# Summing two tiles of squares on VectorE, and two weight blocks in halves, in an eight-core decoder step

## The chip, the cores and the metric

The kernel runs on one Trainium2 chip, as one program on 8 of its cores. Each core has TensorE (PE), VectorE (DVE), ScalarE (ACT), GpSimd (POOL) and SyncE (SP), each with an instruction queue of its own, and they meet only at semaphores. The metric is the device time in microseconds of the slowest core, as the median of several runs. The profile is one execution, read on its slowest core.

## The reference, cut to what matters

One inference step of a two-layer hybrid decoder: a Mamba-2 mixer, an MLP, a chunked gating mixer, another MLP. The part that the first edit touches is the grouped RMS norm after the scan of the Mamba-2 mixer. There are 8 groups of 256 channels:

```python
y = y.reshape(b, l, D_INNER) * jax.nn.silu(z)
yg = y.astype(jnp.float32).reshape(b, l, SSD_GROUPS, D_INNER // SSD_GROUPS)
yg = yg * lax.rsqrt(jnp.mean(yg * yg, axis=-1, keepdims=True) + RMS_EPS)
...
def squared_relu_mlp(h, w_up, w_down):
    a = jax.nn.relu(h @ w_up)
    return (a * a) @ w_down
```

Every mixer and MLP ends in a product with a weight matrix and a residual addition; a last RMS norm with the gain `norm_final_g` closes the step.

## The kernel before

Each core computes 128 tokens (a chunk of the prompt, or two sampled tokens), and for the first mixer the tokens before them too. All weights stream from HBM as 120 blocks of 128 x 2048 float32 (1 MB), in the order of their use. The products keep their precision by a split: ScalarE rounds each block to a high part (`w_hi`, L1049) and VectorE subtracts it from the raw block (`w_lo`, L1326, the low part); three products (high-high, high-low, low-high, `three`, L608) replace one. There are 3 buffers of high and low parts (a fourth from block 31 on) and 7 of raw blocks, later 11. The SyncE queue loads block after block (L500), and waits until the block that held the buffer before has been split.

The order of the work is written out by hand, engine by engine; `prepare(b)` on ScalarE and VectorE splits all blocks up to b that are still to be split. `HALVED` lists blocks whose subtraction VectorE makes in two halves, so that TensorE can begin on the first.

*The first mixer* runs over 8 groups g. TensorE projects the units 0 (B), 1 (C), 2 and 3 (x) and 4 (z) of group g, and between them does the scan of group g - 1 in steps: `scan_1` after unit 0, `scan_2` after unit 2, `scan_3` after unit 3. The sum of squares of group g - 2, `scan_4(g - 2)`, stands between unit 0 of group g and `scan_1(g - 1)`. It is a product with a matrix of ones, which sums over the 128 partitions. A group has 256 channels, two tiles of 128, so there are two products that accumulate in one bank. ScalarE makes the squares at the end of its loop g - 1 (`y_squares`, L1140, into `y_sq`) and later takes the root (`y_root`, L1144). At the end of VectorE's loop g - 1 two weight blocks are prepared one after the other; loop g begins with `taps(g, 0)`, whose first instruction is L1405.

*The last stretch of the mixer* (after the loop) does group 7 and the output product. *The first MLP* (blocks 32 to 63) has eight column chunks c: two blocks "up", then two blocks "down" of the chunk before. Block 36 is the first "down" block. It needs the activations turned to features: ScalarE's high part (L1229) and VectorE's low part (`a_low`, L1616).

*The last MLP* ends with the blocks 118 and 119. `accumulate_last` takes them in the order half, block, tile: all of the first 512 columns, then all of the second, so that VectorE can add the first half to x while TensorE does the second. Then come, for each half, the addition to x (L1595), the gain (L1602) and the square on ScalarE (L1303), with L1307 between the two squares, and a common root, reciprocal and scaling.

Of the kernel before, what the change touches and what calls it, by code (L numbers as in the profile page):

```python
# [155 lines left out]

POOL_LOWS = (B_MLP0 + 1, B_CM + 1, B_MLP1 + 1)

HALVED = (o_block(2, 1), B_MLP0, B_MLP0 + 2)


def program(nc):
# [25 lines left out]
    with ctx:  # L188
# [148 lines left out]
        def aT(src, c):  # L337
# [3 lines left out]
        w_landed = [sem(f"w_landed{i}") for i in range(RAWS + len(EXTRA))]  # L341
        hi_done, lo_done, pool_lo_done, w_used = sem("hi_done"), sem("lo_done"), sem("pool_lo_done"), sem("w_used")
        half_low = sem("half_low")
        first_landed, first_done = sem("first_landed"), sem("first_done")

        x_landed = [sem(f"x_landed{c}") for c in range(NC)]
# [20 lines left out]
        m_done, ce_done, mask_done = sem("m_done"), sem("ce_done"), sem("mask_done")  # L367
        st_mm, hprev_done, st_mul, st_add, st_stored = (
            sem("st_mm"), sem("hprev_done"), sem("st_mul"), sem("st_add"), [sem("st_stored0"), sem("st_stored1")])
        y_mm, y1_done, yz_done, ysq_done, rms_mm = sem("y_mm"), sem("y1_done"), sem("yz_done"), sem("ysq_done"), sem("rms_mm")  # L370
        yroot_done, yr_done, yn_done, yhi_done, ylo_done = (
            sem("yroot_done"), sem("yr_done"), sem("yn_done"), sem("yhi_done"), sem("ylo_done"))
# [96 lines left out]
        @block.sync  # L469
        def _(sp):  # L470
            for c in range(NC):
                dst = x[:, :] if c == NC - 1 else x_early[:, c, :]
                if c == NC - 1:
                    sp.dma_start(feat[:, :], feat_in).then_inc(feat_landed, 16)
                sp.dma_start(dst, x_in[c * CH:(c + 1) * CH, :]).then_inc(x_landed[c], 16)

            sp.dma_start(raw(0)[:, 0:HB // 2], w_in_blocks[0, :, 0:HB // 2]).then_inc(w_landed[0], 16)
            sp.dma_start(w_dt[:, :, :], w_dt_in).then_inc(dtw_landed, 16)
            sp.dma_start(raw(0)[:, HB // 2:], w_in_blocks[0, :, HB // 2:]).then_inc(first_landed, 16)
            sp.dma_start(raw(1), w_in_blocks[1]).then_inc(w_landed[1], 16)  # L480
            for dst, src in ((mask[:, :], mask_in), (tokmask[:, 0, :], tokmask_in), (sel[:, 0, :], sel_in), (cstate[:, :, :, :], cstate_in),
                             (rows[:, 0, :], rows_in[0].partition_broadcast(P)), (cnext[:, :, :, :], cnext_in)):
                sp.dma_start(dst, src).then_inc(const_landed, 16)  # L483
            for b in range(2, BLOCKS):
                slot, before = raw_slot(b)
                if before is not None:
                    sp.wait_ge(hi_done, highs(before))
                    low_made(sp, before)
                    if before == 0:
                        sp.wait_ge(first_done, 2)  # L490
                elif slot == RAWS + 1:

                    sp.wait_ge(yz_done, GROUPS - 1)
                elif slot == RAWS + 2:

                    sp.wait_ge(y1_done, 2 * GROUPS)
                elif slot == RAWS + 3:

                    sp.wait_ge(y_mm, GROUPS)
                sp.dma_start(raw(b), w_in_blocks[b]).then_inc(w_landed[slot], 16)  # L500
            sp.dma_start(gfin[:, 0, :], gfin_in[0].partition_broadcast(P)).then_inc(gfin_landed, 16)
            for half in range(2):
                sp.wait_ge(y_done[half], 1)
                sp.dma_start(y_out[:, half * 512:(half + 1) * 512], y_tile[:, 0, half * 512:(half + 1) * 512])\
                  .then_inc(y_stored, 16)
            sp.wait_ge(y_stored, 32)
# [97 lines left out]
        def _(pe):  # L604
# [169 lines left out]

            def scan_4(g):

                pe.wait_ge(ysq_done, g + 1)
                if g < GROUPS - 2:
                    pe.wait_ge(z_done, g + 2)
                else:  # L780
                    pe.wait_ge(tap_done, 3 * 4 * GROUPS)
                    pe.wait_ge(yroot_done, g)
                for i in range(2):
                    mm = pe.matmul(rms_at(g), ones[:, :], y_sq[:, i, :], start=i == 0, stop=i == 1)  # L784
                mm.then_inc(rms_mm, 1)

            def accumulate(b, left, tile, first=False):

                block_ready(b)
                w = weights(b, 2)  # L790
                for k in range(2):
                    for half in range(2):
                        mm = three(ps[:, ACC + half, :], [t[:, tile + k, :] for t in left],
                                   [p[:, k, half * 512:(half + 1) * 512] for p in w], first and k == 0, False)
                mm.then_inc(w_used, 1)

            def accumulate_last(b, left, tile, norm):

# [122 lines left out]

            def down_last(b, j, norm):
                pe.wait_ge(a_lo_done, j + 1)
                accumulate_last(b, (aT(h_hi, j), aT(h_lo, j)), 0, norm)

            def mlp(base, n, j0):
# [106 lines left out]
        def _(act_e):  # L1033
            split = [0]

            def prepare(end):

                for b in range(split[0], min(end + 1, BLOCKS)):
                    if b == WHOLE:
                        continue  # L1040
                    landed(act_e, b)
                    before = split_buffer(b)[1]
                    if before is not None:
                        used(act_e, before)
                    elif b == SPARE:

                        act_e.wait_ge(unit_done, 5 * GROUPS)
                    cols = slice(0, HB // 2 if b == 0 else HB)
                    nc.scalar.activation(high(b)[:, cols], raw(b)[:, cols], ACT.Copy).then_inc(hi_done, 1)  # L1049
                split[0] = max(split[0], end + 1)  # L1050
# [265 lines left out]
        def _(dve):  # L1316
            split = [0]

            def prepare(end):

                for b in range(split[0], min(end + 1, BLOCKS)):
                    if b in POOL_LOWS or b == WHOLE:
                        continue
                    dve.wait_ge(hi_done, highs(b))
                    cols = slice(0, HB // 2 if b == 0 else HB)
                    nc.vector.tensor_tensor(low(b)[:, cols], raw(b)[:, cols], high(b)[:, cols].bitcast(F32),  # L1326
                                            ALU.subtract).then_inc(lo_done, 1)
                split[0] = max(split[0], end + 1)
# [182 lines left out]
            def add_out(g):  # L1511
# [6 lines left out]
                part = x[:, half * 512:(half + 1) * 512]  # L1518
                nc.vector.tensor_tensor(part, part, ps[:, unit_bank(g, "o"), :], ALU.add).then_inc(o_added, 1)

            for g in range(GROUPS):
                taps(g, 0)
                if g:
                    scan_inputs(g - 1)
# [32 lines left out]
                    prepare_next()  # L1557


            prepare(o_block(3, 1))  # L1560
            scan_inputs(GROUPS - 1)
            norm_y(GROUPS - 2)
# [20 lines left out]
            def add_products(n, last):  # L1583

                prepare(last + 1)
                for half in range(2):
                    if n == 0:
                        dve.wait_ge(o_done, W_OUT - 1 + half)
                        dve.wait_ge(o_added, 3 - half)
                    elif half == 0:  # L1590
                        dve.wait_ge(acc_half, n)
                    else:
                        used(dve, last)
                    part = x[:, half * 512:(half + 1) * 512]
                    nc.vector.tensor_tensor(part, part, ps[:, ACC + half, :], ALU.add).then_inc(x_added, 1)  # L1595
                    if n < 3:
                        low_features(n, half)
                    else:
                        cols = slice(half * 512, (half + 1) * 512)
                        dve.wait_ge(x_added, 2 * n + half + 1)  # L1600
                        dve.wait_ge(gfin_landed, 16)
                        nc.vector.tensor_tensor(y_tile[:, 0, cols], x[:, cols], gfin[:, 0, cols], ALU.mult).then_inc(gained, 1)  # L1602

            def norm(n, third):
                if n == 0:
# [13 lines left out]
            def mlp(base, n, j0):  # L1619
                norm(n, base + 2)  # L1620
                for c in range(FC):
                    if c:
                        prepare(place(MLP_ORDER, base, "up", c, 0) + (AHEAD if c > 2 and n == 0 else 2))
                        a_low(j0 + c - 1)
                    if n == 0 and c == 1:

                        dve.wait_ge(b_hi_done, 1)
                        nc.vector.tensor_tensor(b_lo.bitcast(F32R), b_cols, b_hi, ALU.subtract).then_inc(b_lo_done, 1)
                    prepare(place(MLP_ORDER, base, "up", c, 1) + (AHEAD if c else 2))
                    if n == 0 and c == 1:  # L1630
                        states(GROUPS - 1)
                prepare(place(MLP_ORDER, base, "down", FC - 2, 0) + 2)
                a_low(j0 + FC - 1)
# [178 lines left out]
```

## Time and profile before

| | us |
|---|---|
| runs (three), median | 542.22 (540.02 to 542.96) |
| profiled execution | 541.35 |
| span of its slowest core (core 5) | 539.6 |
| spans of all cores | 536.9 to 539.6 |
| TensorE busy | 519.0 (96%) |
| VectorE busy | 446.9 (83%) |
| ScalarE busy | 395.4 (73%) |
| moved from and to HBM | 134.97 MB, mean 250 GB/s |

Busy time is an average over stages, and the stages have different limits. A TensorE that is listed as busy is not at its peak, since its products overlap and their ends are modelled. An engine's idle time is listed before the instruction that ends it, with the instruction that released it.

### The profile page before, as it was taken

How to read it: one execution, taken by the hardware profiler on the slowest of the kernel's cores; microseconds unless marked ns; L12 is line 12 of the kernel's file. 1: busy time of each engine (PE TensorE's matmuls, PEld its weight loads, DVE VectorE, ACT ScalarE, POOL GpSimd, SP SyncE). 2: the span in 40 equal slices, each digit the busy share in tenths (PEclk: the TensorE clock that was granted, in tenths of full speed). 3: DMA queues.
4: the chain of work that ended last, by engine and by line, in shares of the span. 5: the costliest groups of instructions: out<-in, count | busy, mean ns of one | idle time of the engine just before them, and what ended most of it. 6: DMA issues, size and time to landing. Idle time of an engine off the chain costs nothing.

```text
span 539.6 us, 7224 instructions; the slowest of 8 cores (536.9 to 539.6 us)
## 1 busy us (share of the span) xinstructions
PE 519.0 (96%) x2700; PEld 432.8 (80%) x2700; DVE 446.9 (83%) x559; ACT 395.4 (73%) x454; POOL 58.0 (11%) x68
## 2 busy tenths in 40 slices
PE   3999999999999999999999999999999999999995
PEld 3778888888888888988668888887788887888873
DVE  2658889898989988889779888878899869888884
ACT  5657658575747586668698887879997689688872
POOL 2301201010101020201125000030000030000000
PEclk9989999999999999999999999999999999999998
DMA  8896434353545364618896999999999999999961
GB/s 207 309 338 220 155 118 157 117 157 118 155 160 193 109 197 183 222 71 278 256 341 233 312 335 344 338 341 341 336 338 338 346 347 336 347 326 343 349 258 39
DMA packets 21507, 134.97 MB, mean 250 GB/s; under 512 B 3072, under 2 KB 3904, under 8 KB 6240
## 3 DMA queue, kind: packets, MB, share of 16 engines
q1 hardware_dynamic: 19584, 129.53, 71.3%
q0 software_dynamic: 1888, 4.98, 2.9%
q8 instruction: 22, 0.36, 0.3%
q14 instruction: 13, 0.11, 0.1%
HBM read 131.65 MB, written 2.79 MB: 249 GB/s over the span
## 4 chain that ended last, share of the span: by engine, by line
PE 78%; ACT 8%; DMA 6%; issue 3%; DVE 2%; SPq 2%; ACTq 0%
PE ps L608 64%; DMA w_raw<-w_blocks 6%; ACT w_hi L1049 3%; PE ps L740 2%; PE ps L712 2%; DVE w_lo L1326 2%; PE ps L749 2%; ACT h L1049 2%; PE ps L915 1%; PE ps L768 1%; PE ps L771 1%; SPq L483 1%; PE ps L784 1%; PE ps L730 1%; PE ps L714 1%
## 5 line engine op out<-in xcount | busy, mean ns | idle before, releaser
L1326 DVE TENSOR_TENSOR w_lo<-w_raw,w_hi 128x2048 fp32r<-128x2048 f32 (+1 forms) x81 | 183.2, 2280 | 33.2 <-ACT w_hi L1049 32.6
L608 PE MATMUL ps<-w_hi,h 128*128 128x512 f32 (+1 forms) x656 | 198.1, 376 | 3.0 <-DVE h L1616 1.5
L1049 ACT ACTIVATE w_hi<-w_raw 128x2048 fp32r<-128x2048 f32 (+1 forms) x83 | 156.4, 1897 | 9.5 <-DMA w_raw<-w_blocks 5.7
L608 PEld LDWEIGHTS ps<-w_hi,h 128*128 128x128 f32 x656 | 119.6, 188 | 26.2 <-DVE h L1616 2.4
L608 PE MATMUL ps<-w_lo,h 128*128 128x512 f32 (+1 forms) x328 | 121.1, 369 | 0.0
L608 PE MATMUL ps<-h,w_hi 128*128 128x512 f32 x368 | 116.1, 397 | 0.0
L608 PEld LDWEIGHTS ps<-h,w_hi 128*128 128x128 f32 x368 | 68.8, 190 | 13.7
L608 PE MATMUL ps<-h,w_lo 128*128 128x512 f32 x184 | 72.4, 393 | 0.0
L608 PEld LDWEIGHTS ps<-w_lo,h 128*128 128x128 f32 x328 | 61.9, 189 | 9.4
L608 PE MATMUL ps<-h 128*128 128x512 f32 x264 | 64.6, 392 | 0.1
L608 PEld LDWEIGHTS ps<-h 128*128 128x128 f32 x264 | 49.3, 188 | 11.2 <-issue 0.5
L1414 DVE SCALAR_TENSOR_TENSOR arena<-ps,feat_sb,arena 128x511 f32<-128x511 f32 (+2 forms) x72 | 53.7, 746 | 1.7
L1326 DVE TENSOR_TENSOR h<-w_raw,h 128x2048 fp32r<-128x2048 f32 x18 | 41.1, 2286 | 2.2 <-ACT h L1049 2.2
L608 PEld LDWEIGHTS ps<-h,w_lo 128*128 128x128 f32 x184 | 34.9, 190 | 7.5
L1049 ACT ACTIVATE h<-w_raw 128x2048 fp32r<-128x2048 f32 x20 | 38.2, 1908 | 0.6 <-PE ps L608 0.4
L1108 ACT ACTIVATE arena<-ps,feat_sb 128x512 f32<-128x512 f32 x24 | 18.6, 777 | 22.3 <-PE ps L608 22.3
L1229 ACT ACTIVATE h<-ps 128x512 fp32r<-128x512 f32 x20 | 12.0, 599 | 26.0 <-PE ps L915 26.0
L1326 DVE TENSOR_TENSOR w_lo<-arena,w_hi 128x2048 fp32r<-128x2048 f32 x11 | 25.0, 2288 | 5.1 <-ACT w_hi L1049 5.1
L1049 ACT ACTIVATE w_hi<-arena 128x2048 fp32r<-128x2048 f32 x13 | 24.7, 1909 | 1.9 <-PE ps L608 1.9
L1182 ACT ACTIVATE arena<-ps 128x256 f32<-128x256 f32 x8 | 3.1, 384 | 26.6 <-PE ps L608 26.6
L556 POOL DMA_DIRECT2D arena<-hstate x8 | 4.6, 576 | 131.7 <-DVE arena L1470 131.7
L1616 DVE TENSOR_TENSOR h<-ps,h 128x512 fp32r<-128x512 f32 x20 | 13.7, 687 | 4.0 <-ACT h L1229 4.0
(223 smaller groups left out, 679.3 us busy)
## 6 DMA issues: line engine op xcount, KB each, us to landing
w_raw<-w_blocks SPq DMA_DIRECT2D x102, 1024.0 KB, 15.8
arena<-w_blocks SPq DMA_DIRECT2D x17, 1024.0 KB, 14.2
arena<-hstate POOLq DMA_DIRECT2D x8, 256.0 KB, 3.0
st_out<-arena POOLq DMA_DIRECT2D x8, 256.0 KB, 3.0
arena<-x_in SPq DMA_DIRECT2D x3, 512.0 KB, 5.5
w_raw<-w_blocks SPq DMA_DIRECT2D x2, 512.0 KB, 11.5
x<-x_in SPq DMA_DIRECT2D x1, 512.0 KB, 8.4
arena<-wmix POOLq DMA_DIRECT2D x1, 512.0 KB, 10.7
```

Of the source, the lines that this page charges most:

```text
L483: sp.dma_start(dst, src).then_inc(const_landed, 16)
L608: mm = pe.matmul(out, left[a], right[b], start=first and n == 0, stop=last and n == 2)
L712: pe.matmul(ps[:, bank, 0:2 * (TS - t0)].rearrange("p (a t) -> p a t", a=2), w[0][:, k, P:2 * P], h[:, :, k, t0:TS], start=k == 0, stop=False)
L714: mm = pe.matmul(ps[:, bank, 0:TS - t0], w[1][:, k, P:2 * P], h[:, 0, k, t0:TS], start=False, stop=k == KT - 1)
L740: mm = pe.transpose(ps[:, bank, c * CH:(c + 1) * CH], a[:, n, c * CH:(c + 1) * CH], ident[:, :])
L749: pe.matmul(ps[:, B_BTR, GD:2 * GD], b_tok[:, c, :], xdt[:, c, :], start=c == 0, stop=c == NC - 2)
L1049: nc.scalar.activation(high(b)[:, cols], raw(b)[:, cols], ACT.Copy).then_inc(hi_done, 1)
L1108: nc.scalar.activation(act_tile(g, i), src, ACT.Identity, bias=feat[:, c0 + 4:c0 + 5], scale=feat[:, c0 + 3:c0 + 4]).then_inc(tap0_done, 1)
L1229: nc.scalar.activation(aT(h_hi, j), ps[:, turned(j), :].rearrange("p (k t) -> p k t", t=CH), ACT.Copy)\
L1326: nc.vector.tensor_tensor(low(b)[:, cols], raw(b)[:, cols], high(b)[:, cols].bitcast(F32), ALU.subtract).then_inc(lo_done, 1)
L1414: nc.vector.scalar_tensor_tensor(out=dst, in0=src, scalar=feat[:, c0 + tap:c0 + tap + 1], in1=dst, op0=ALU.mult, op1=ALU.add).then_inc(tap ...
L1616: nc.vector.tensor_tensor(aT(h_lo, j), ps[:, turned(j), :].rearrange("p (k t) -> p k t", t=CH), aT(h_hi, j).bitcast(F32), ALU.subtract).th ...
```

## The change

1. For groups 0 to 6 VectorE adds the second tile of squares onto the first, and TensorE makes one product instead of two, waiting for the addition (`y_summed`) instead of the squares. Group 7 stays as it was. The addition stands at the head of VectorE's loop, and for group 6 after the loop.
2. Block 36 joins `HALVED`: VectorE makes the first half of its low part, then `a_low(0)`, then the second half, and `accumulate` waits for the halves one at a time.
3. The last block is loaded, rounded and subtracted in two halves. `accumulate_end` takes the last two blocks in the order block, tile, half. The two additions to x come first, the two gains after both.

```diff
-HALVED = (o_block(2, 1), B_MLP0, B_MLP0 + 2)
+HALVED = (o_block(2, 1), B_MLP0, B_MLP0 + 2, B_MLP0 + 4)
...
-                sp.dma_start(raw(b), w_in_blocks[b]).then_inc(w_landed[slot], 16)
+                if b == BLOCKS - 1:
+                    sp.dma_start(raw(b)[:, 0:HB // 2], w_in_blocks[b, :, 0:HB // 2]).then_inc(last_landed, 16)
+                    sp.dma_start(raw(b)[:, HB // 2:], w_in_blocks[b, :, HB // 2:]).then_inc(w_landed[slot], 16)
+                else:
+                    sp.dma_start(raw(b), w_in_blocks[b]).then_inc(w_landed[slot], 16)
...
             def scan_4(g):
-                pe.wait_ge(ysq_done, g + 1)
+                if g < GROUPS - 1:
+                    pe.wait_ge(y_summed, g + 1)
+                else:
+                    pe.wait_ge(ysq_done, g + 1)
...
-                for i in range(2):
-                    mm = pe.matmul(rms_at(g), ones[:, :], y_sq[:, i, :], start=i == 0, stop=i == 1)
+                last = 0 if g < GROUPS - 1 else 1
+                for i in range(last + 1):
+                    mm = pe.matmul(rms_at(g), ones[:, :], y_sq[:, i, :], start=i == 0, stop=i == last)
...
             def accumulate(b, left, tile, first=False):
-                block_ready(b)
+                if b not in HALVED:
+                    block_ready(b)
                 w = weights(b, 2)
                 for k in range(2):
+                    if b in HALVED:
+                        tile_ready(b, 2 * k)
...
+            def accumulate_end(b, left):
+                for j in range(2):
+                    w = weights(b + j, 2)
+                    for k in range(2):
+                        if j == 0 and k == 0 or j == 1 and k == 1:
+                            block_ready(b + j)
+                        elif j:
+                            pe.wait_ge(last_low, 1)
+                        for half in range(2):
+                            mm = three(ps[:, ACC + half, :], [t[:, 2 * j + k, :] for t in left],
+                                       [p[:, k, half * 512:(half + 1) * 512] for p in w], False, j == 1 and k == 1)
+                            if j == 1 and k == 1 and half == 0:
+                                mm.then_inc(acc_half, 1)
+                    mm.then_inc(w_used, 1)
...
+                    if b == BLOCKS - 1:
+                        act_e.wait_ge(last_landed, 16)
+                        used(act_e, before)
+                        nc.scalar.activation(high(b)[:, 0:HB // 2], raw(b)[:, 0:HB // 2], ACT.Copy).then_inc(last_high, 1)
+                        landed(act_e, b)
+                        nc.scalar.activation(high(b)[:, HB // 2:], raw(b)[:, HB // 2:], ACT.Copy).then_inc(hi_done, 1)
+                        continue
...
+                    if b == BLOCKS - 1:
+                        dve.wait_ge(last_high, 1)
+                        nc.vector.tensor_tensor(low(b)[:, 0:HB // 2], raw(b)[:, 0:HB // 2], high(b)[:, 0:HB // 2].bitcast(F32),
+                                                ALU.subtract).then_inc(last_low, 1)
+                        dve.wait_ge(hi_done, highs(b))
+                        nc.vector.tensor_tensor(low(b)[:, HB // 2:], raw(b)[:, HB // 2:], high(b)[:, HB // 2:].bitcast(F32),
+                                                ALU.subtract).then_inc(lo_done, 1)
+                        continue
...
+            def sum_squares(g):
+                dve.wait_ge(ysq_done, g + 1)
+                nc.vector.tensor_tensor(y_sq[:, 0, :], y_sq[:, 0, :], y_sq[:, 1, :], ALU.add).then_inc(y_summed, 1)
+
             for g in range(GROUPS):
+                if g > 1:
+                    sum_squares(g - 2)
                 taps(g, 0)
...
+            prepare(o_block(2, 0))
+            sum_squares(GROUPS - 2)
             prepare(o_block(3, 1))
             scan_inputs(GROUPS - 1)
...
-                    else:
-                        cols = slice(half * 512, (half + 1) * 512)
-                        dve.wait_ge(x_added, 2 * n + half + 1)
...
+                for half in range(2 if n == 3 else 0):
+                    cols = slice(half * 512, (half + 1) * 512)
+                    dve.wait_ge(x_added, 2 * n + half + 1)
+                    dve.wait_ge(gfin_landed, 16)
+                    nc.vector.tensor_tensor(y_tile[:, 0, cols], x[:, cols], gfin[:, 0, cols], ALU.mult).then_inc(gained, 1)
...
-                    if c:
+                    if c == 1 and n == 0:
+                        prepare(base + 3)
+                        prepare_half(base + 4, 0)
+                        a_low(0)
+                        prepare_half(base + 4, 1)
+                    elif c:
```

## Rows read from the trace of the kernel before

**Rows 1.** Stretches: from:to length, busy (instructions) of PE, PEld, DVE, ACT, POOL, PEclk, DMA share, GB/s.

```profile
108.00:135.00 27.00, 27.00 (x167) 23.50 (x166) 23.91 (x45) 18.20 (x26) 3.16 (x4) 1.00 0.43 137
283.00:300.00 17.00, 16.98 (x77) 14.06 (x78) 16.96 (x11) 15.23 (x12) 8.42 (x11) 1.00 0.72 256
300.00:372.00 72.00, 71.99 (x332) 59.08 (x331) 59.32 (x42) 58.11 (x52) 5.92 (x2) 1.00 1.00 335
```

**Rows 2.** Waits of the SyncE queue: total us, times, longest.

```profile
SPq L446 <- DVE w_lo L1326: 360.6, 80, 15.4
```

**Rows 3.** Timeline near the end, ScalarE: start, us, engine, line, operands, [idle before <-releaser].

```profile
520.53 1.92 ACT L1049 ACTIVATE h<-w_raw 128x2048 fp32r<-128x2048 f32 x1 [0.19 <-DMA w_raw<-w_blocks]
```

**Rows 4.** Timeline of TensorE in loop 2: the two products of squares, and what follows.

```profile
80.95 0.61 PE L784 MATMUL ps<-arena,ones 128*128 128x128 f32 x4
81.32 0.48 PE L730 MATMUL ps<-yT_hi,ones 128*128 128x512 f32 x1
```

**Rows 5.** Timeline of VectorE across the same place.

```profile
77.90 4.61 DVE L1326 TENSOR_TENSOR w_lo<-w_raw,w_hi 128x2048 fp32r<-128x2048 f32 x2 [1.18 <-ACT w_hi L1049]
82.43 0.16 DVE L1405 TENSOR_TENSOR conv_rows<-ps,arena 128x6 f32<-128x6 f32 x1
```

**Rows 6.** Timeline of VectorE in loop 3, its scan inputs.

```profile
113.97 0.28 DVE L1440 TENSOR_TENSOR arena<-ps,mask_sb 128x128 f32<-128x128 f32 x1
114.17 0.41 DVE L1442 TENSOR_TENSOR arena<-arena 128x256 f32<-128x256 f32 x1
```

**Rows 7.** Timeline of VectorE around block 36.

```profile
280.07 2.29 DVE L1326 TENSOR_TENSOR w_lo<-arena,w_hi 128x2048 fp32r<-128x2048 f32 x1 [1.38 <-ACT w_hi L1049]
282.28 0.68 DVE L1616 TENSOR_TENSOR h<-ps,h 128x512 fp32r<-128x512 f32 x1
...
283.00 2.28 DVE L1326 TENSOR_TENSOR w_lo<-w_raw,w_hi 128x2048 fp32r<-128x2048 f32 x1
```

**Rows 8.** Timeline of TensorE, 256 to 300 us.

```profile
261.81 0.71 PE L784 MATMUL ps<-arena,ones 128*128 128x128 f32 x4 [0.30 <-ACT arena L1140]
...
283.02 0.50 PE L608 MATMUL ps<-w_hi,h 128*128 128x512 f32 x1 [1.28 <-DVE h L1616]
```

**Rows 9.** Timeline of ScalarE in loop 1: the SiLU of the z unit.

```profile
75.68 0.38 ACT L1182 ACTIVATE arena<-ps 128x256 f32<-128x256 f32 x1 [3.41 <-PE ps L608]
```

**Rows 10.** Timeline of TensorE in loop 7: the products of squares.

```profile
224.89 0.61 PE L784 MATMUL ps<-arena,ones 128*128 128x128 f32 x4
```

**Rows 11.** Timeline of VectorE in loop 7: the first instruction of `taps(7, 0)`.

```profile
226.36 0.16 DVE L1405 TENSOR_TENSOR conv_rows<-ps,arena 128x6 f32<-128x6 f32 x1
```

**Rows 12.** Timeline of all engines after the loop.

```profile
247.75 4.49 DVE L1326 TENSOR_TENSOR w_lo<-w_raw,w_hi 128x2048 fp32r<-128x2048 f32 x2
...
249.33 0.61 PE L784 MATMUL ps<-arena,ones 128*128 128x128 f32 x4
...
251.97 0.60 ACT L1126 ACTIVATE arena<-ps 128x512 f32<-128x512 f32 x1 [0.49 <-PE ps L741]
```

**Rows 13.** Timeline of all engines at the end.

```profile
526.99 1.52 PE L608 MATMUL ps<-h 128*128 128x512 f32 x6
...
529.22 0.50 PE L608 MATMUL ps<-w_hi,h 128*128 128x512 f32 x1 [0.70 <-DVE w_lo L1326]
...
531.62 0.63 ACT L1303 ACTIVATE arena<-x 128x512 f32<-128x512 f32 x1 [4.70 <-DVE x L1595]
...
532.38 0.30 ACT L1307 ACTIVATE ss<-ss,eps 128x1 f32<-128x1 f32 x1
...
533.22 0.39 PE L608 MATMUL ps<-w_hi,h 128*128 128x512 f32 x1
...
534.43 0.63 ACT L1303 ACTIVATE arena<-x 128x512 f32<-128x512 f32 x1 [1.75 <-DVE x L1595]
```

**Rows 14.** One stretch near the start, columns as in rows 1.

```profile
32.00:44.00 12.00, 12.00 (x50) 9.82 (x49) 8.79 (x31) 6.65 (x11) 2.03 (x2) 0.87 1.01 335
```

**Rows 15.** Timeline of TensorE near the start.

```profile
30.03 1.08 PE L652 MATMUL ps<-arena 64*128 64x32 f32 x8 [0.99 <-ACT arena L1076]
```

More of the change, by code:

```diff
@@ L343, in program @@
         half_low = sem("half_low")
+        last_landed, last_high, last_low = sem("last_landed"), sem("last_high"), sem("last_low")
         first_landed, first_done = sem("first_landed"), sem("first_done")
@@ L369, in program @@
             sem("st_mm"), sem("hprev_done"), sem("st_mul"), sem("st_add"), [sem("st_stored0"), sem("st_stored1")])
+        y_summed = sem("y_summed")
         y_mm, y1_done, yz_done, ysq_done, rms_mm = sem("y_mm"), sem("y1_done"), sem("yz_done"), sem("ysq_done"), sem("rms_mm")
@@ L923, in down_last @@
                 pe.wait_ge(a_lo_done, j + 1)
+                if norm == 3:
+                    accumulate_end(b, (aT(h_hi, j), aT(h_lo, j)))
+                    return
                 accumulate_last(b, (aT(h_hi, j), aT(h_lo, j)), 0, norm)
@@ L1040, in prepare @@
                         continue
+                    before = split_buffer(b)[1]
+                    if b == BLOCKS - 1:
[5 more added lines that the diff above has]
+                        continue
                     landed(act_e, b)
-                    before = split_buffer(b)[1]
                     if before is not None:
@@ L1597, in add_products @@
                         low_features(n, half)
-                    else:
-                        cols = slice(half * 512, (half + 1) * 512)
-                        dve.wait_ge(x_added, 2 * n + half + 1)
-                        dve.wait_ge(gfin_landed, 16)
-                        nc.vector.tensor_tensor(y_tile[:, 0, cols], x[:, cols], gfin[:, 0, cols], ALU.mult).then_inc(gained, 1)
+                for half in range(2 if n == 3 else 0):
[3 more added lines that the diff above has]
+                    nc.vector.tensor_tensor(y_tile[:, 0, cols], x[:, cols], gfin[:, 0, cols], ALU.mult).then_inc(gained, 1)
             def norm(n, third):
```

## The prediction

> **What bounds the kernel now.** I read the busy time by stage first, then who waits for whom, then the order of instructions around each edit. In the first 250 us (eight groups of the state-space mixer) TensorE is busy for every microsecond of a stretch while the DMA engines are at 0.43 [rows 1]: what delays TensorE there delays the kernel. The transfers do not run ahead, because the SyncE queue waits for buffers that VectorE's subtractions release [rows 2]. From about 283 us to 300 us VectorE has no free time (16.96 of 17.00 us), and from 300 to 372 us the DMA engines are at 1.00 [rows 1]. Near the end one split on ScalarE (row at 520.53) is released by a transfer's landing [rows 3]; after it TensorE sets the pace again.
>
> **Part 1, the squares.** For groups 0 to 6 the change drops one of the two products in `scan_4` and adds a VectorE addition that TensorE waits for. The gain: four passes take from 80.95 to the next line's start at 81.32, 0.37 us [rows 4], so two passes fewer give 0.18 us a group.
>
> The cost is decided by the place in VectorE's queue. `sum_squares(g - 2)` stands at the head of loop g, behind the two weight subtractions that close loop g - 1. TensorE reaches `scan_4(g - 2)` right after `project(g, 0)`. In loop 2 the two subtractions start at 77.90, and VectorE takes its next instruction, the L1405 of `taps(2, 0)`, at 82.43 [rows 5]; TensorE started the product of squares at 80.95 [rows 4]. So the product now waits for an addition that cannot start before 82.43. The squares themselves are not late; ScalarE makes them while VectorE is still on its second subtraction.
>
> The addition does not occur in the trace. The nearest row is a 128x128 `TENSOR_TENSOR`, L1440, with one operand in PSUM: 0.28 us. Bounds: the tiny L1405 at 0.16 below, the 128x256 L1442 with all operands in SBUF, 0.41, above [rows 5, 6]. I take 0.28, the same size. The signal from VectorE to TensorE takes 0.06 us: L1616 ends at 282.28 + 0.68 = 282.96 and TensorE starts at 283.02 [rows 7, 8]. After a wait the first product takes 0.10 us longer: the four passes read 0.71 at 261.81, against 0.61 in flow [rows 4, 8].
>
> - TensorE starts the product at 82.43 + 0.28 + 0.06 = 82.77.
> - What follows it starts 0.10 + 0.37 - 0.18 = 0.29 later, at 83.06, instead of 81.32. That is 1.7 us late, the dropped product already counted.
>
> Queued behind the wait on TensorE are `scan_1(g - 1)`, the next projections and `scan_2`; ScalarE's exponentials and VectorE's scan inputs of that loop wait for `scan_1`. All of it moves, and none of it catches up, because the two subtractions are anchored to TensorE: they follow ScalarE's splits, and these follow its SiLU of the z unit, which waits for TensorE (75.68, idle 3.41 [rows 9]). Whatever moves TensorE's z unit moves the subtractions by the same amount, and so the wait returns in the next loop. The pattern stands six times (loops 2 to 7): VectorE's next instruction comes 82.43 - 80.95 = 1.48 us after the product's start in the first and 226.36 - 224.89 = 1.47 us in the last [rows 4, 5, 10, 11]. Six times 1.7 is **10.2 us**. With the bounds of the addition and without the restart cost it is 1.5 to 1.9 each, 9.0 to 11.4 in all. VectorE's own 0.28 us per loop is hidden: it moves `taps(g, 0)`, whose results TensorE wants later, and TensorE is 1.7 us later by then.
>
> The seventh addition (group 6) stands between two subtractions after the loop; `prepare(o_block(2, 0))` before it adds no work, since the loop has already prepared that block. The pair starts at 247.75 and takes 4.49, 2.2 to the second's start; so the addition runs at 249.95 to 250.23 and TensorE starts the product at 250.29 instead of 249.33, less 0.18, plus 0.10: **+0.9 us**. It is passed on: ScalarE's scan exponentials at 251.97 wait for the `scan_1` behind it [rows 12]. Bounds 0.5 to 1.1. Group 7 keeps two products.
>
> **Part 2, block 36 in two pieces.** TensorE is idle 1.28 us before 283.02, waiting for L1616, which stands behind the whole subtraction of block 36 (280.07, 2.29) [rows 7, 8]. With half of it (1.15) ahead, L1616 ends about 1.1 us earlier and TensorE starts at about 281.9. But VectorE's work is the same, and the next block's subtraction (283.00, 2.28) starts 0.1 later if anything. TensorE's twelve products of block 36 (0.228 each, see part 3) are through at 284.7 and then wait for block 37, ready at 283.00 + 0.1 + 2.28 = 285.4; before, it began block 37 at 283.02 + 12 x 0.228 = 285.76. What is left is 0.3 to 0.4 us, and the stretch behind it is VectorE's (16.96 of 17.00) and then the transfers' (1.00) [rows 1], to which it gives nothing. On the other side, block 36's second half ends later than the whole did (281.90 + 1.15 = 283.05 against 282.36), by 0.7 us, and with it comes the release of its buffer. I take **0**, between -1.15 and +0.7.
>
> **Part 3, the last block.** Before, TensorE does six products from 526.99 (1.52), is idle 0.70 and does 18 more from 529.22; the last starts at 533.22 [rows 13]. That is 0.228 us apiece. In the new order twelve products need only block 118, and the 13th starts at 526.99 + 12 x 0.228 = 529.73; block 119, usable at 529.22 even in one piece and earlier in halves, keeps nothing waiting: 24 products from 526.99, the last starting at 532.23, 1.0 us earlier. The two halves of the accumulator now end 3 products apart, so ScalarE becomes the bound. Before, the sixth product after the restart started at 530.46 and the first square at 531.62, 1.16 later; its L1307 ended at 532.38 + 0.30 = 532.68. Now the 21st product starts at 531.55, the first square at 532.71, and L1307 ends at 533.77; the second square, at 534.43 before, starts at 533.80. Gain **0.6 us**, bounds 0.3 to 1.0. The two gain multiplications moved behind both additions run on VectorE meanwhile. The halved transfer is hidden: ScalarE reaches block 119 after waiting for the landing of 118 [rows 3], and more pieces of its own work lie between. On SyncE one more issue now stands ahead of the transfer of the final gain, which is wanted only after both additions.
>
> **Sum.** 10.2 + 0.9 + 0 - 0.6 = +10.5 us. The profiled execution took 541.35 (span 539.6 and 1.75 around it), so 551.85; the median of the runs, 542.22, lies 0.87 above it, and the forecast for a median is **552.7 us**. All lower bounds together: 9.0 + 0.5 - 1.15 - 1.0 = +7.4 (549.6); all upper: 11.4 + 1.1 + 0.7 - 0.3 = +12.9 (555.1). About 0.5% is what a measurement of this kernel can tell from no change.
>
> **Rivals.**
> *The addition is covered (faster).* If VectorE were through with its second subtraction 1.8 us earlier in each loop, before 80.6 in loop 2, TensorE would not wait and only the gains stay: 7 x 0.18 = 1.3, block 36 up to 1.15, the end 0.6, together 3.0: 539.2. For it: VectorE has idle time in each loop (1.18 before the subtractions [rows 5]). Against: that idle is a wait for ScalarE, and no edit moves it. 5 in 100.
> *The second half gives the delay back.* From 300 us the transfers are the bound, so a delay ahead of them costs nothing if they start no later. For: 1.00 DMA share, a landing on the path [rows 1, 3]. Against: in the first half they wait for buffers, which the subtractions release [rows 2], and these move with TensorE. All given back: 542.22 - 0.6 = 541.6; half: 547. 7 in 100, 4 of it within 0.5% of before.
> *The clock falls after each wait.* After a gap of 0.99 us and small products (L652) at 30 us, the granted clock averaged 0.87 from 32 to 44 us [rows 14, 15], stretches at 1.2 instead of 2.4 GHz: 12 x 0.13 = 1.6 us lost. Six such falls add 9.4: 562. Against: the gap of 1.28 us before 283.02 [rows 8] is followed by a clock of 1.00 [rows 1]; but the new gap is longer, about 1.6 us as the profile lists idle time (1.8 less the tail of the product before). 8 in 100. The Trainium skill ("TensorE: Matmul & The Clock Gate", Part 1: The HAM clock gate) has the throttled state as the default, which activity releases; by that rule each new wait is a chance of a fall, and the time would be between 553 and 562. The row at 30 us agrees with it, the gap before 283.02 does not show a fall.
>
> **Numbers.** The forecast has 80 in 100. Slower by over 0.5%: 80 + 8 + 3 (half given back) = 91; within 0.5%: 4; faster: 5. The likeliest case's own range is 549.6 to 555.1; with the runs' own spread (540.02 to 542.96) and part of the neighbouring cases I give 547.0 to 558.0, which leaves out the covered addition, the full give-back and the six falls.
>
> **What would show it.** Right: TensorE idle about 1.6 us before the product of squares in six loops, released by VectorE; groups 1.7 us longer from group 1's projections on; VectorE's addition at 0.28 directly behind the second subtraction; a wait on TensorE for block 37 where there was one for L1616; no idle of TensorE between the first and the last product of the last two blocks. Wrong: the addition ahead of a subtraction, an idle below 1 us, an end of the kernel that hangs on unchanged landing times at the end, or a granted clock under 1.00 inside the loops.

## The result, and the profile after

The changed kernel takes 552.55 us in the median of four runs (550.88 to 553.86), the kernel before 541.97 beside it: a ratio of 1.0192, interval 1.0173 to 1.0212, or +10.6 us. The forecast was 552.7 us, from +10.5. Medians of times and of cores, given below, are taken from undisturbed runs alone, as the ratios are.

The line numbers have moved: the product of squares is L794 now (L784 before), the addition L1570, the whole subtraction L1373 (L1326), the first instruction of `taps` L1452 (L1405). First the waits of TensorE on the slowest core of the profiled execution (total us, times, longest); before, the only wait for squares was ScalarE's 0.30 [rows 8].

```profile
PE ps L794 <- DVE arena L1570: 10.8, 7, 1.7
...
PE ps L944 <- ACT arena L1292: 2.1, 1, 2.1
```

Seven new waits of at most 1.7 us, released by the addition. Next VectorE and then TensorE in loop 2 (timeline of the changed kernel; the places of rows 4 and 5), and the product of squares in later loops and after the loop:

```profile
76.34 4.62 DVE L1373 TENSOR_TENSOR w_lo<-w_raw,w_hi 128x2048 fp32r<-128x2048 f32 x2 [1.18 <-ACT w_hi L1088]
80.87 0.28 DVE L1570 TENSOR_TENSOR arena<-arena 128x128 f32<-128x128 f32 x1
81.07 0.15 DVE L1452 TENSOR_TENSOR conv_rows<-ps,arena 128x6 f32<-128x6 f32 x1
...
79.16 0.39 PE L614 MATMUL ps<-h,w_lo 128*128 128x512 f32 x1
81.21 0.49 PE L794 MATMUL ps<-arena,ones 128*128 128x128 f32 x2 [1.67 <-DVE arena L1570]
81.45 0.48 PE L736 MATMUL ps<-yT_hi,ones 128*128 128x512 f32 x1
...
110.06 0.49 PE L794 MATMUL ps<-arena,ones 128*128 128x128 f32 x2 [1.66 <-DVE arena L1570]
...
233.61 0.49 PE L794 MATMUL ps<-arena,ones 128*128 128x128 f32 x2 [1.66 <-DVE arena L1570]
...
258.54 0.28 DVE L1570 TENSOR_TENSOR arena<-arena 128x128 f32<-128x128 f32 x1
...
258.88 0.49 PE L794 MATMUL ps<-arena,ones 128*128 128x128 f32 x2 [0.80 <-DVE arena L1570]
```

Read the first three rows together: VectorE is never idle between the two subtractions and the addition, and TensorE starts 81.21 - 80.87 = 0.34 after the addition does. From loop 2 to loop 7 five loops take 233.61 - 81.21 = 152.40 us, where they took 224.89 - 80.95 = 143.94 before [rows 4, 10]: 1.69 more each. From 80 to 262 us TensorE is idle for 182.00 - 171.69 = 10.3 us; between two waits it is as busy as before, and its granted clock is 1.00 (first two stretches below, columns as in rows 1):

```profile
80.00:262.00 182.00, 171.69 (x1030) 147.41 (x1031) 156.21 (x279) 116.72 (x163) 19.48 (x25) 1.00 0.45 149
110.00:137.00 27.00, 26.95 (x164) 23.34 (x164) 22.52 (x45) 16.70 (x25) 3.16 (x4) 1.00 0.37 133
294.00:312.00 18.00, 17.48 (x80) 14.14 (x79) 17.97 (x11) 15.56 (x12) 8.42 (x11) 1.00 0.81 271
...
536.00:539.50 3.50, 3.50 (x10) 2.68 (x10) 3.05 (x3) 2.14 (x4) 0.00 (x0) 0.52 0.02 5
```

The second row begins as the wait that ends at 110.06 is nearly over and closes before the next one, so it shows the work between two waits (26.95 of 27 us); the first row holds the waits.

Block 36 in the changed kernel, VectorE and then TensorE (the places of rows 7 and 8):

```profile
289.50 1.23 DVE L1381 TENSOR_TENSOR w_lo<-arena,w_hi 128x1024 fp32r<-128x1024 f32 x1 [1.38 <-ACT w_hi L1088]
290.64 0.68 DVE L1671 TENSOR_TENSOR h<-ps,h 128x512 fp32r<-128x512 f32 x1
291.24 1.21 DVE L1381 TENSOR_TENSOR w_lo<-arena,w_hi 128x1024 fp32r<-128x1024 f32 x1
...
292.49 2.28 DVE L1373 TENSOR_TENSOR w_lo<-w_raw,w_hi 128x2048 fp32r<-128x2048 f32 x1
...
291.38 0.50 PE L614 MATMUL ps<-w_hi,h 128*128 128x512 f32 x1 [0.19 <-DVE h L1671]
...
294.92 0.47 PE L614 MATMUL ps<-w_hi,h 128*128 128x512 f32 x1 [0.53 <-DVE w_lo L1373]
```

The wait for L1671 shrank from 1.28 to 0.19 and another of 0.53, for block 37's subtraction, has come up behind it. From 294 us on VectorE has 17.97 of 18.00 us (third row above).

The end of the changed kernel on the slowest core, all engines (the places of rows 3 and 13):

```profile
531.66 1.91 ACT L1088 ACTIVATE h<-w_raw 128x2048 fp32r<-128x2048 f32 x1 [0.90 <-DMA w_raw<-w_blocks]
...
534.87 0.66 PE L944 MATMUL ps<-ident,arena 128*128 128x128 f32 x4 [2.05 <-ACT arena L1292]
535.28 0.48 PE L614 MATMUL ps<-w_hi,h 128*128 128x512 f32 x1
...
545.41 0.63 ACT L1342 ACTIVATE arena<-x 128x512 f32<-128x512 f32 x1 [7.27 <-DVE x L1650]
...
546.16 0.29 ACT L1346 ACTIVATE ss<-ss,eps 128x1 f32<-128x1 f32 x1
546.49 0.63 ACT L1342 ACTIVATE arena<-x 128x512 f32<-128x512 f32 x1
```

No product after 535.28 waits, and the second square follows L1346 directly (546.16 + 0.29 = 546.45). But on this core a transfer lands late (0.90 at 531.66, and five more such waits of ScalarE from 507 us on), TensorE stands idle for 2.05 us, and its granted clock averages 0.52 from 536.0 to 539.5 (fourth stretch above). Core 0, at 546.7 us instead of 551.6, has no such wait after 300 us.

Stages by marks that both kernels have (starts of the first and last product of squares, of the first and last transposes in the MLPs, and of the first product for the second mixer's norm; medians over the cores, us):

| | before | after |
|---|---|---|
| start to first product of squares | 78.55 | 80.25 |
| to last product of squares | 181.3 | 190.5 |
| to first transposes (first MLP) | 16.1 | 16.1 |
| to the second mixer's norm | 93.9 | 93.7 |
| to last transposes (last MLP) | 151.6 (all cores 151.5 to 152.3) | 151.5 to 152.3 on five cores; 152.9 to 154.0 on three |
| to the end | 15.5 | 14.8 |

### The profile page after: what moved, and what is told of

Same layout as the page of the kernel before. It is cut to its first block, busy times and chain, and to the rows that moved or that the text cites. A ratio compares the mean times of both kernels' runs of the same rounds, so it can differ in the third digit from the quotient of the medians.

```text
span 551.6 us, 7207 instructions; the slowest of 8 cores (546.5 to 551.6 us)
## 1 busy us (share of the span) xinstructions
PE 520.1 (94%) x2686; PEld 431.2 (78%) x2686; DVE 449.1 (81%) x568; ACT 396.4 (72%) x455; POOL 58.0 (11%) x68
## 4 chain that ended last, share of the span: by engine, by line
PE 71%; ACT 12%; DVE 8%; DMA 5%; issue 3%; SPq 0%; ACTq 0%
PE ps L614 55%; ACT w_hi L1088 6%; DVE w_lo L1373 5%; DMA w_raw<-w_blocks 4%; PE ps L718 2%; PE ps L746 2%; PE ps L755 2%; DMA x<-x_in 2%; ACT h L1088 1%; PE ps L944 1%; PE ps L774 1%; PE ps L777 1%; PE ps L794 1%; PE ps L720 1%; PE ps L736 1%
## 5 line engine op out<-in xcount | busy, mean ns | idle before, releaser
L1373 DVE TENSOR_TENSOR w_lo<-w_raw,w_hi 128x2048 fp32r<-128x2048 f32 (+1 forms) x80 | 181.1, 2279 | 30.3 <-ACT w_hi L1088 30.0
L1088 ACT ACTIVATE w_hi<-w_raw 128x2048 fp32r<-128x2048 f32 (+1 forms) x82 | 154.5, 1896 | 8.4 <-DMA w_raw<-w_blocks 4.7
L614 PE MATMUL ps<-h,w_hi 128*128 128x512 f32 x368 | 114.9, 393 | 0.0
L1373 DVE TENSOR_TENSOR h<-w_raw,h 128x2048 fp32r<-128x2048 f32 x18 | 41.1, 2285 | 3.1 <-ACT h L1088 3.1
L1373 DVE TENSOR_TENSOR w_lo<-arena,w_hi 128x2048 fp32r<-128x2048 f32 x10 | 22.7, 2286 | 3.3 <-ACT w_hi L1088 3.3
L524 POOL TENSOR_TENSOR yT_hi<-mask_sb,arena 128x512 fp32r<-128x512 f32 x8 | 9.3, 1157 | 76.6 <-PE ps L747 59.4
## 6 DMA issues: line engine op xcount, KB each, us to landing
arena<-wmix POOLq DMA_DIRECT2D x1, 512.0 KB, 10.3
```

The costliest lines, as they stand in the source:

```text
L524: nc.gpsimd.tensor_tensor(a_masked[i], mask[:, :].unsqueeze(1).broadcast_to([P, HPG, CH]), a_parts[:, i, HPG * g:HPG * g + HPG].unsqueeze( ...
L614: mm = pe.matmul(out, left[a], right[b], start=first and n == 0, stop=last and n == 2)
```

## The experiments

Two measures are used. The time is that of the slowest core. Beside it stand the span of the median core, and how far the slowest core lies above it (medians over the runs). Times in one block of the table were taken on one chip. The ratios are worked out from the runs, not from the two medians, and differ from their quotient by up to 0.24%.

| kernel | us | ratio to before, 95% | median core | slowest above it |
|---|---|---|---|---|
| before | 539.71 | | 537.2 | 0.9 |
| squares_only | 551.37 | 1.0207 (1.0180 to 1.0233) | 548.1 | 0.9 |
| without_squares | 539.19 | 0.9985 (0.9971 to 0.9999) | 536.3 | 1.1 |
| wait_only | 551.49 | 1.0217 (1.0185 to 1.0248) | 548.7 | 1.1 |
| early_addition | 540.09 | 0.9983 (0.9965 to 1.0002) | 535.8 | 2.1 |
| *second chip:* before | 541.04 | | 537.3 | 2.1 |
| block36_only | 540.94 | 1.0001 (0.9988 to 1.0015) | 537.3 | 2.0 |
| end_order_only | 540.47 | 0.9992 (0.9976 to 1.0008) | 536.7 | 1.9 |
| early_six | 540.33 | 0.9979 (0.9956 to 1.0003) | 535.3 | 3.0 |
| early_six_swap | 537.60 | 0.9948 (0.9928 to 0.9968) | 535.1 | 0.8 |
| *third chip:* before | 539.89 | | 537.2 | 0.9 |
| before_swap | 539.52 | 0.9992 (0.9982 to 1.0002) | 537.2 | 0.7 |
| after_swap | 550.14 | 1.0186 (1.0165 to 1.0207) | 547.3 | 1.1 |
| *fourth chip:* before | 539.64 | | 537.2 | 0.8 |
| after_beside_swap | 552.15 | 1.0233 (1.0201 to 1.0264) | 547.5 | 3.0 |
| after_swap_again | 550.26 | 1.0193 (1.0171 to 1.0216) | 547.3 | 1.3 |

**Each part alone.** squares_only is the kernel before with edit 1, without_squares the changed kernel without it.

```diff
             def scan_4(g):
-                pe.wait_ge(ysq_done, g + 1)
+                if g < GROUPS - 1:
+                    pe.wait_ge(y_summed, g + 1)
...
+                if g > 1:
+                    sum_squares(g - 2)
                 taps(g, 0)
```

> The squares' part alone, on the kernel before. If the addition's late place is the cause: +11 us on the kernel before (six waits of 1.7 us net, and 0.9 for the seventh), TensorE idle 10 to 11 us ahead of the product of squares, loops 28.85 us instead of 27.15. If the loss sits in another part of the change or in their interplay: under +5 us.

> The two other parts alone (block 36 in pieces, last block in pieces, new order at the end), on the kernel before. The prediction's sum gives -0.6 us (bounds -2.1 to +0.4); by the traces, which show 0.2 us less in the first MLP and 0.7 us less at the end, -0.9 us. If these parts bring on the late transfers near the end that some cores show, the stretch from the second mixer to the last transposes is 1 to 2.5 us longer on several cores and the time is not below that of the kernel before.

Measured: +11.7 and -0.5 us by the medians; on the median core, +10.9 and -0.9. The squares account for the whole loss, and the other two edits for a small gain, which only just clears the interval (0.9971 to 0.9999).

**Addition or place.** wait_only keeps both products and has VectorE copy one element per partition at the place of the addition, with the same signal to TensorE; the addition is left out.

```diff
+            def sum_squares(g):
+                dve.wait_ge(ysq_done, g + 1)
+                nc.vector.tensor_copy(ss[:, 15:16], eps[:, 0:1]).then_inc(y_summed, 1)
```

> Both products of squares stay and VectorE adds nothing: at the place of the addition stands a copy of one element per partition, after the same wait for the squares, and TensorE waits for it. If the place in VectorE's queue is the price: TensorE is as late as with the addition (0.12 us earlier by the smaller instruction, 0.18 later by the second product), so +11 us, 10.5 to 11.5. If the addition's own time or the single product is the price: under +3 us.

Measured: 551.49, +11.8 by the medians, and +11.5 on the median core, the upper end of what was expected. In its timeline (loop 2, VectorE, then TensorE) the copy costs 0.15 and the wait is still there:

```profile
76.35 4.62 DVE L1331 TENSOR_TENSOR w_lo<-w_raw,w_hi 128x2048 fp32r<-128x2048 f32 x2 [1.18 <-ACT w_hi L1054]
80.88 0.15 DVE L1528 COPY ss<-eps 128x1 f32<-128x1 f32 x1
...
81.08 0.71 PE L789 MATMUL ps<-arena,ones 128*128 128x128 f32 x4 [1.53 <-DVE ss L1528]
81.55 0.48 PE L731 MATMUL ps<-yT_hi,ones 128*128 128x512 f32 x1
```

So the price is that of the place in the queue. An instruction of half the length there costs what the addition costs, and a little more: TensorE starts 0.14 us earlier (0.20 after the copy's start, where it was 0.34), and with the second product its next line comes 0.47 after that start instead of 81.45 - 81.21 = 0.24.

**The same addition earlier.** early_addition is the changed kernel with ScalarE's squares ahead of its second split, and the addition between VectorE's two subtractions.

```diff
+                if g:
+                    y_squares(g - 1)
...
-                if g > 1:
-                    sum_squares(g - 2)
                 taps(g, 0)
...
+                if g:
+                    sum_squares(g - 1)
```

> The whole change, but VectorE adds between its two subtractions at the end of the loop, and ScalarE makes the squares ahead of its second split instead of behind it. If the place is the price: the addition is through at about 80.5 in the time of the kernel before, ahead of TensorE's 80.95, no wait for it in the loops; 7 x 0.18 = 1.3 us gained there, with the other parts -2.2 us on the kernel before (bounds -3.0 to -1.0). If any dependence of TensorE on VectorE at this point costs, or the moved squares delay ScalarE's second split and so the weights: slower than the kernel before.

Measured: 540.09 beside 539.71: no gain that the interval can tell from none, where 2.2 us were expected. The timeline of its VectorE in loop 2 shows the addition between the two subtractions:

```profile
77.74 0.29 DVE L1570 TENSOR_TENSOR arena<-arena 128x128 f32<-128x128 f32 x1
78.16 2.29 DVE L1373 TENSOR_TENSOR w_lo<-w_raw,w_hi 128x2048 fp32r<-128x2048 f32 x1
80.37 0.15 DVE L1452 TENSOR_TENSOR conv_rows<-ps,arena 128x6 f32<-128x6 f32 x1
```

Its waits on TensorE (total us, times, longest) hold the addition once, for group 6 after the loop, where there were seven:

```profile
PE ps L794 <- DVE arena L1570: 0.8, 1, 0.8
```

The median core gained 1.4 us (537.2 to 535.8), but the slowest core lies 2.1 above it instead of 0.9, and that took most of the gain back. The expectation had no term for this. Of what the median core is short of 2.2, group 6's wait is the larger part: without it, in early_six below, the median core gains 2.0.

**The small edits alone.** block36_only is the kernel before with block 36 in `HALVED`; end_order_only has the new order of the last two blocks, with block 119 in one piece.

> The part on block 36 alone, on the kernel before. Prediction: 0 us, since TensorE's earlier start turns into a wait for block 37. By the traces, 0.2 us less in the first MLP. If the shorter wait were worth itself: -1.15 us. If the later release of block 36's buffer counts (the transfers behind it), the stretch before the last transposes is longer on some cores, and the slowest core up to 0.7 us later.

> Only the new order of the last two blocks and of the gains, on the kernel before; block 119 is loaded, rounded and subtracted in one piece. Prediction: -0.6 us, as with the halves, since the 13th product comes at 529.73 and block 119 is ready at 529.22: the order alone gives the gain. If the halves give it: 0 us or slower, since the half of the accumulator that was ready early now ends late.

Measured: 540.94, no change; and 540.47, whose ratio can't be told from 1, but the last stage takes 14.8 us on six of the eight cores (15.5 before) and the median core 536.7 instead of 537.3. Halving the last block, left out here, adds nothing to that: its 14.8 is that of the whole change. In block36_only the stage of the first MLP takes 93.7 to 93.8 against 93.9 to 94.0 in end_order_only on the same chip, whose first MLP is unchanged; the median core stays at 537.3.

**The rest of the wait, and the late transfers.** early_six lets group 6 keep its two products. early_six_swap also has the blocks 48 and 50 exchange their raw buffers, since block 48's transfer waits at the head of SyncE's queue for the low part of block 40.

```diff
-EXTRA = ((29,), (36, 46, 54), (40, 48) + tuple(range(57, 120, 8)), (39, 49, 58))
+EXTRA = ((29,), (36, 46, 54), (40, 50) + tuple(range(57, 120, 8)), (39, 49, 58))
```

> As early_addition, but group 6 keeps two products and no addition, as group 7. That run left one wait of 0.8 us, for group 6's addition behind the loop. Without it the median core should be 0.6 us quicker than in early_addition (535.9 us there, so 535.3). If the transfers near the end are what the slowest core hangs on, the kernel's time gains less than that: 539.5 to 540.1 us, with 2 to 3 us between the median core and the slowest.

> As early_six, and blocks 48 and 50 swap their raw buffers: block 48's transfer, at the head of the SyncE queue, then waits for the subtraction of block 38 and no longer for that of block 40, some 5 us later, while the DMA engines have idle time (0.72 busy from 283 to 300 us before). If late transfers hold back the slowest cores near the end, the stretch before the last transposes is 151.5 us on every core and the slowest core lies under 1 us above the median one: 537.5 to 538.3 us, faster than the kernel before by 0.4 to 0.5%. If the transfers' rate in the second half is the limit whenever they start, nothing changes against early_six.

Measured: 540.33 and 537.60. The median cores are alike (535.3, 535.1), and what differs is the distance of the slowest core: 3.0 (0.6 to 5.0 in ten runs) and 0.8 (0.2 to 3.1 in six). SyncE's issues (start, time, operands, count) in early_six from 283 us:

```profile
283.61 0.33 SPq L506 DMA_DIRECT2D w_raw<-w_blocks  x1
291.54 0.80 SPq L506 DMA_DIRECT2D arena<-w_blocks  x2
292.43 6.63 SPq L506 DMA_DIRECT2D w_raw<-w_blocks  x4
```

In early_six_swap, from 281 us:

```profile
281.51 2.53 SPq L506 DMA_DIRECT2D w_raw<-w_blocks  x2
287.24 2.53 SPq L506 DMA_DIRECT2D arena<-w_blocks  x2
292.24 4.73 SPq L506 DMA_DIRECT2D w_raw<-w_blocks  x3
```

In early_six nothing is issued from 283.94 to 291.54, and then six transfers follow one on another. With the exchange the issues are spread. The kernel before has the gap too:

```profile
285.35 0.33 SPq L500 DMA_DIRECT2D w_raw<-w_blocks  x1
293.28 0.80 SPq L500 DMA_DIRECT2D arena<-w_blocks  x2
```
The stretch from 281 to 300 us in early_six (columns as in rows 1; the DMA share is the last but one):

```profile
281.00:300.00 19.00, 18.49 (x84) 15.01 (x83) 18.97 (x13) 17.30 (x13) 8.41 (x11) 1.00 0.83 289
```

And in early_six_swap:

```profile
281.00:300.00 19.00, 18.47 (x86) 15.34 (x86) 18.97 (x12) 16.16 (x13) 8.43 (x11) 1.00 1.00 319
```

The DMA engines, at 0.83 without the exchange, are at 1.00 with it. Both rows are of the slowest core of one execution, and the one with the exchange (core 2) is late all the same: its ScalarE waits 3.7 us in all for transfers after 300 us, and TensorE 1.85 before the last transposes. So the traces show that the issues are spread, and not that this is what brings the slowest core nearer; for that there are only the times.

**The exchange by itself.** The same line in the kernel before and in the changed one; the changed kernel was then run with and without it on one chip.

> The kernel before with one edit alone: the blocks 48 and 50 exchange their raw buffers, so that the transfer of block 48 no longer stands at the head of SyncE's queue waiting for the low half of block 40. Theory (late transfers hold only the slowest cores, and before they held them by about 0.9 us over the median core): 0 to -1 us, ratio 0.998 to 1.000. Rival (the exchange is what made the fastest version fast, whatever the squares do): -2 us or more, ratio 0.996 or below.

> The changed kernel with the same exchange of the two raw buffers. Theory (the waits in the loops set the price, the late transfers add 1.5 to 2.5 us on the slowest cores alone): 550 to 551.5 us, ratio 1.015 to 1.019, all waits of TensorE for the additions unchanged. Rival (a good part of the price came from late transfers): under 548, ratio below 1.012. Rival (late transfers were chance of the runs): no change, 1.019 to 1.021.

> The changed kernel unaltered, on one chip with the version that exchanges the two raw buffers, to separate the price on every core from that on the slowest core. Sum of the stages read so far: 537.2 (median core of before) + 1.7 + 9.2 - 0.2 - 0.7 = 547.2 for a core whose transfers come in time. Theory (late transfers hold single cores, by an amount that differs from chip to chip): median core 547 to 548, slowest core 1 to 3 us above it, time 550 to 552.6.

> The changed kernel with the blocks 48 and 50 exchanging raw buffers, on the chip of the unaltered one. Theory: median core 547.2 to 547.4, slowest core about 1 us above it, time 550 (549.5 to 550.5), so faster than the unaltered one by 0 to 2 us, by as much as the slowest core of the unaltered one lies higher. Rival (the exchange does nothing and the chip alone decides): the same slowest core above the median one as in the unaltered kernel.

Measured: 539.52 beside 539.89, no difference; 550.14; and, on one chip, 552.15 against 550.26. The exchange does nothing for the kernel before where the slowest core lies only 0.9 above the median one. In the changed kernel it brings the slowest core from 3.0 to 1.3 above, at the same median core (547.5, 547.3). The intervals of the two ratios (1.0201 to 1.0264, 1.0171 to 1.0216) still touch, so the 1.9 us are likely rather than certain; the pair with early addition (3.0 to 0.8) points the same way. before_swap ran on a chip where the kernel before has only 0.9 us to lose in this way. On the second chip it has 2.1, and there the exchange was not tried on it. So the 2.2 us that early_six_swap gains on the median core don't hang on the exchange (early_six has 2.0 of them); how much of the other 1.3 the exchange alone would give the kernel before is not shown.

## Why the prediction was right, point by point

*The squares* (forecast +10.2 in six loops and +0.9 after). The addition took 0.284 us where 0.28 was taken; TensorE started 0.34 after the addition's start (0.28 + 0.06 forecast) and lost 1.69 per loop (1.7 forecast). The dropped product was put at 0.18 and is worth 0.23: after a wait the next line comes 0.47 behind two products (wait_only) and 0.24 behind one, and in early_six, where six groups drop it without a wait, the stage from the first to the last product of squares takes 179.9 us instead of 181.3. Group 6's product came 25.27 us after group 5's, instead of 24.44 [rows 10, 12]: +0.8. On the median core squares_only gives 548.1 - 537.2 = +10.9, against 11.1. wait_only shows that the place in VectorE's queue was the cause, as argued, not the addition's length. That the wait returns in each loop, because the subtractions hang on ScalarE's splits and these on TensorE's z unit, fits the seven waits of the trace; early_addition, where the addition no longer stands behind the second subtraction, has none in the loops.

*Block 36* (forecast 0). The wait moved to block 37, as worked out: 0.53 us where 285.4 - 284.7 gives 0.7. The stage came out 0.2 us shorter: what is left of the gain at block 37, put at 0.3 to 0.4, is not all lost in the stretch behind it, as the forecast had it. In block36_only the time shows none of it (1.0001).

*The end* (forecast -0.6). Measured -0.7 in the last stage, with ScalarE the bound, as forecast: the second square directly behind L1346.

*Adding the observed parts:* +1.7 (to the first product of squares), +9.2 (to the last), 0, -0.2 and -0.7 make +10.0 from medians read stage by stage; the median core of after_beside_swap and of after_swap lies 10.1 to 10.3 us above that of before.

*What the forecast did not have* is the slowest core. The prediction took the slowest core of before as its base and let it move with the rest: it has no term for the distance to the median core. That distance differs by chip (before: 0.8 to 0.9 on three chips, 2.1 on another; 539.6 against 537.1 in the profiled execution of before, 2.5) and by kernel (after: 2.9 and 3.0). On the fourth chip it made the loss 12.5 us instead of 10.3. The first comparison gave 10.6, close to what the median core loses; that both kernels had some 2.5 to 2.9 of it there would explain this, but rests on one execution of before and is argued, not shown. In the two executions traced, the distance has different causes. On core 5 of before it lies ahead of the first product of squares (80.95, where the median is 78.55), with TensorE's idle 0.99 and the lower clock behind it [rows 14, 15]; each later stage is within 0.3 us of the median. On core 1 of the changed kernel 1.0 lies there (81.21, median 80.25), 2.1 in the stage up to the last transposes, and 1.6 in the last. So it is in part luck that the measured time lies 0.15 us from the forecast.

*The rivals.* The covered addition: no loop has it, the wait is 1.66 to 1.67 us in each loop shown. The delay given back by the transfers: the stages after the mixer are within 0.2 us of before on undisturbed cores, but for the last with its own edit, so nothing was given back. The clock that falls after each wait: from 80 to 262 us, with seven waits, it is 1.00 on all eight cores. The Trainium skill ("TensorE: Matmul & The Clock Gate", Part 1: The HAM clock gate) has throttled as the default state, which activity releases. By that rule a wait could have cost clock: after the one of 2.05 us at 534.87 the trace has 0.52, while after the waits of 1.67, and after one of 1.92 on core 6, it has 1.00.

*Still open:* why single cores get their last transfers late in the changed kernel more than in the kernel before. Neither block 36 alone (2.0 on a chip where before had 2.1) nor the end alone (1.9) nor the squares alone (0.9, before 0.9) shows it; without_squares has 1.1 and early_addition 2.1. In the traced executions, one of each kernel and not all from one chip, ScalarE's waits for transfers after 300 us come to 7.8 and 5.0 us on two cores of block36_only, 3.3 on one of end_order_only and 2.3 on one of without_squares, and to 0.8 at most on any core of before, squares_only and wait_only. So it is not the squares that bring them there, and the other two edits are suspects, not more. The exchange of buffers speaks for a part of the gap in SyncE's issues near 290 us; the gap alone is not enough, as the kernel before has it and waits 0.7 us at most.

The version that beats both kernels is early_six_swap: 537.60 us, a ratio of 0.9948 (0.9928 to 0.9968). It makes the addition where VectorE has its operands and TensorE doesn't yet want the result; it also has the other two edits, worth 0.9 on the median core, and the exchange.

## What to carry to other kernels

A small operation given to another engine costs what stands ahead of it in that engine's queue, not its own duration: compare the time at which the queue reaches the place with the time at which the consumer would have started, and multiply by the loops if the queue hangs on that consumer. If the answer is a wait, look for a place one long instruction earlier before giving the idea up. Read the slowest core against the median one as well: a gain on the median core can vanish from the metric through late transfers on one.

## What the runs showed of the hardware that was not expected

- The clock after a gap: waits of 1.66 us ahead of dense products left the granted clock at 1.00; one of 2.05 us at 534.87 was followed by 0.52, near the lower of the two levels (1.2 and 2.4 GHz), from 536.0 to 539.5 and by 0.99 from 539.5 on. On that core the last stage took 16.4 us instead of 14.8. But core 6 of the same execution has nearly the same gap at the same place and no fall:

```profile
534.77 0.66 PE L944 MATMUL ps<-ident,arena 128*128 128x128 f32 x4 [1.92 <-ACT arena L1292]
...
534.70:538.30 3.60, 3.53 (x18) 3.00 (x19) 3.06 (x4) 2.59 (x5) 0.00 (x0) 1.00 0.02 6
```

Nor is it the length alone: before the last transposes, gaps of 1.85 (early_six_swap, core 2) and 2.88 us (early_addition, core 6) were followed by 0.58 over 3.5 and 3.7 us, gaps of 2.33 (early_six, core 2), 2.39 (early_addition, core 1) and 2.64 (block36_only, core 2) by 1.00.

- A subtraction in halves costs VectorE more than a whole one: 1.23 + 1.21 us against 2.28.
- A copy of one element a partition took 0.15 us on VectorE, more than half of the 0.28 for 128 elements.
